# A first loop over x with two tiles, dt behind it, and GpSimd's sums and weight halves on VectorE

### What does this kernel compute?

```python
xn = rms_norm(x, p['norm_mix_g'])
proj = xn @ p['w_in']
q, k, v, gu, gv, z, xbc, dt_raw, gates = jnp.split(proj, _split_points(IN_WIDTHS), axis=-1)
y_a = window_attention(q, k, v, ...)
y_b = spatial_gating(gu, gv, ...)
y_c = ssd_branch(z, xbc, dt_raw, ...)     # depthwise conv of 3 taps on xbc, then a scan over all tokens
...
h = x + merged @ p['w_out']
hn = rms_norm(h, p['norm_ff_g'])
ff = jnp.square(jax.nn.relu(hn @ p['w_ff1'])) @ p['w_ff2']
return h + ff
```

### What was edited?

The loop over x now computes tiles 0 and 1 for each slice; the sums of squares and the dt product follow behind the loop. x has six slots (four as before and two new ones). VectorE adds the squares and makes the whole low half of a weight; GpSimd makes neither. `xo` is made later, from the high and low halves, with the root multiplied in, so that the evacuations of u, q, z, gate and C copy. The order of the first loads is another: both weights come ahead of the second slice. The diff, cut to its core:

```diff
@@ -70,11 +70,11 @@
-NRAW, NPART = 4, 3
+NRAW, NPART, NX = 4, 3, 6
-    nc = bass.Bass("TRN2", target_bir_lowering=False)
+    nc = bass.Bass("TRN2", target_bir_lowering=False, dynamic_dma_scratch_size=1024)
@@ -130,7 +130,7 @@
         bias_row = onehot[0:HEADS]
-        xin, raw, conv = stage, stage[:, 0:2], stage[:, 2:4]
+        raw, conv = stage[:, 0:2], stage[:, 2:4]
@@ -264,6 +265,10 @@
+        def x_slot(k):
+            s = k % NX
+            return stage[:, s, 0:TX] if s < 4 else xin_more[:, s - 4]
+
         def channel(n):
@@ -281,28 +286,23 @@
                         sp.wait_ge(w_low, SPLIT[before] + 1)
-                        sp.wait_ge(w_low_p, SPLIT[before] + 1)
                     elif before >= 0:
                 def load_x(k):
-                    if k >= 4:
-                        sp.wait_ge(x_low, 2 * (k - 3))
-                        sp.wait_ge(squared, k - 3)
-                        sp.wait_ge(xo_ready, k - 3)
-                    sp.dma_start(xin[:, k % 4, 0:TX], a["x_T"][:, k]).then_inc(x_in[k % 4], 16)
+                    if k >= NX:
+                        sp.wait_ge(x_low, 2 * (k - NX + 1))
+                        sp.wait_ge(squared, k - NX + 1)
+                    sp.dma_start(x_slot(k), a["x_T"][:, k]).then_inc(x_in[k % NX], 16)
                 load_x(0)
+                load_w(0)
+                load_w(1)
+                for k in range(1, NX):
+                    load_x(k)
                 sp.dma_start(wdt[:], a["w_dt"]).then_inc(wdt_in, 16)
-                load_w(0)
-                load_x(1)
-                load_x(2)
-                load_x(3)
-                load_w(1)
-                load_x(4)
-                load_x(5)
                 for dst, name in zip((masks, conv_wb, tok_mask), EARLY):
@@ -319,6 +319,7 @@
                         sp.wait_ge(state_read, KD)
+                        sp.wait_ge(own_kept, NALL)
                         sp.wait_ge(unit_full, FIRST["u"] - NALL)
@@ -578,34 +578,41 @@
-                weights_ready(0)
+                def sum_squares(g, bank):
+                    c0, n = GROUPS[g]
+                    pe.matmul(ps[:, bank, 0:n], ONES, total[:, c0:c0 + n], start=True, stop=True).then_inc(root_summed, 1)
+
+                def dt_product(g, bank):
+
+                    out = ps[:, bank, 0:GROUPS[g][1]]
+                    for k in range(KD):
+                        pe.matmul(out[0:64], wdt_s[:, k].rearrange("p i h -> p (i h)"), columns(0, k, g), start=k == 0, stop=False,
+                                  skip_group_check=True)
+                        mm = pe.matmul(out[0:32], wdt_s[:, k, 0], columns(1, k, g), start=False, stop=k == KD - 1, skip_group_check=True)
+                    mm.then_inc(dt_full, 1)
+
                 for k in range(KD):
                     pe.wait_ge(x_low, 2 * k + 2)
-                    for g in range(3):
-                        mm = products(all_bank(0, g)[:, 0:GROUPS[g][1]], 0, k, columns(0, k, g), columns(1, k, g), k == 0, k == KD - 1)
-                        if k == KD - 1:
-                            mm.then_inc(all_full, 1)
-                    pe.wait_ge(wdt_low, 1)
-                    for g in range(3):
-                        bank = ps[:, M[g], 0:GROUPS[g][1]]
-                        pe.matmul(bank[0:64], wdt_s[:, k].rearrange("p i h -> p (i h)"), columns(0, k, g), start=k == 0, stop=False,
-                                  skip_group_check=True)
-                        mm = pe.matmul(bank[0:32], wdt_s[:, k, 0], columns(1, k, g), start=False, stop=k == KD - 1, skip_group_check=True)
-                        if k == KD - 1:
-                            mm.then_inc(dt_full, 1)
-                dense_all(1, 0)
+                    for n in range(2):
+                        if k == 0:
+                            weights_ready(n)
+                        for g in range(3):
+                            mm = products(all_bank(n, g)[:, 0:GROUPS[g][1]], n, k, columns(0, k, g), columns(1, k, g), k == 0, k == KD - 1)
+                            if k == KD - 1:
+                                mm.then_inc(all_full, 1)
+                pe.wait_ge(early_in, 16 * N_EARLY)
                 pe.wait_ge(added, KD - 1)
-                pe.wait_ge(early_in, 16 * N_EARLY)
-                pe.wait_ge(dt_copied, 2)
-                for g in range(2):
-                    c0, n = GROUPS[g]
-                    pe.matmul(ps[:, M[g], 0:n], ONES, total[:, c0:c0 + n], start=True, stop=True).then_inc(root_summed, 1)
-                dense_all(1, 1)
+                sum_squares(0, M[0])
+                sum_squares(1, M[1])
                 pe.wait_ge(root_logged, 1)
-                c0, n = GROUPS[2]
-                pe.matmul(ps[:, M[0], 0:n], ONES, total[:, c0:c0 + n], start=True, stop=True).then_inc(root_summed, 1)
-                pe.wait_ge(dt_copied, 3)
-                dense_all(1, 2)
+                sum_squares(2, M[0])
+                pe.wait_ge(wdt_low, 1)
+                pe.wait_ge(root_logged, 2)
+                dt_product(0, M[1])
+                pe.wait_ge(root_logged, 3)
+                dt_product(1, M[0])
+                pe.wait_ge(dt_copied, 1)
+                dt_product(2, M[1])
@@ -639,7 +646,7 @@
                     if kind == "u" and i == 0:
-                        pe.wait_ge(xo_ready, KD)
+                        pe.wait_ge(xo_ready, 4)
                     for k in range(KD):
@@ -759,25 +766,24 @@
+                act.wait_ge(ready0, 1)
+                act.activation(sq_total[:, 0:1], eps[:], ACT.Square)
                 act.wait_ge(gain_in, 16)
                 for k in range(KD):
-                    act.wait_ge(x_in[k % 4], 16 * (k // 4 + 1))
-                    src = xin[:, k % 4]
+                    act.wait_ge(x_in[k % NX], 16 * (k // NX + 1))
+                    src = x_slot(k)
                     act.activation(xh[:, 0, k], src[:, 0:HALO], ACT.Identity, scale=norm_g[:, 0, k:k + 1]).then_inc(x_high, 1)
                     if k == 0:
-                        act.wait_ge(wdt_in, 16)
-                        act.activation(wdt_s[:, :, 0], wdt[:], ACT.Identity).then_inc(wdt_high, 1)
                         high_half(0)
+                        high_half(1)
                     if k >= 3:
                     act.activation(total[:] if k == 0 else sq[:, k % 2], src[:, 0:TX], ACT.Square).then_inc(squared, 1)
-                    if k == 2:
-                        high_half(1)
-                high_half(2)
-                for g, (c0, w) in enumerate(GROUPS):
-                    act.wait_ge(dt_full, g + 1)
-                    act.activation(dt_raw[:, c0:c0 + w], ps[0:64, M[g], 0:w], ACT.Identity).then_inc(dt_copied, 1)
+                    if k == 5:
+                        act.wait_ge(wdt_in, 16)
+                        act.activation(wdt_s[:, :, 0], wdt[:], ACT.Identity).then_inc(wdt_high, 1)
+                        high_half(2)
                 act.wait_ge(ready0, 2)
@@ -785,6 +791,9 @@
                     act.activation(r[:], r[:], ACT.Exp, scale=-0.5).then_inc(rooted, 1)
+                for g, (c0, w) in enumerate(GROUPS):
+                    act.wait_ge(dt_full, g + 1)
+                    act.activation(dt_raw[:, c0:c0 + w], ps[0:64, M[(1, 0, 1)[g]], 0:w], ACT.Identity).then_inc(dt_copied, 1)
                 high_half(3)
@@ -1004,7 +1013,7 @@
                     dve.wait_ge(w_high, m + 1)
-                    dve.tensor_tensor(w_lo[:, s, 0:6], w_raw[:, n % NRAW, 0:6], w_hi[:, s, 0:6].bitcast(F32), ALU.subtract).then_inc(w_low, 1)
+                    dve.tensor_tensor(w_lo[:, s], w_raw[:, n % NRAW], w_hi[:, s].bitcast(F32), ALU.subtract).then_inc(w_low, 1)
@@ -1048,9 +1057,15 @@
                 dve.wait_ge(gain_in, 16)
+                def add_square(k):
+                    dve.wait_ge(squared, k + 1)
+                    if k > 1:
+                        dve.wait_ge(added, k - 1)
+                    dve.tensor_tensor(total[:], total[:], sq[:, k % 2], ALU.add).then_inc(added, 1)
+
                 for k in range(KD):
-                    src = xin[:, k % 4]
-                    dve.wait_ge(x_in[k % 4], 16 * (k // 4 + 1))
+                    src = x_slot(k)
+                    dve.wait_ge(x_in[k % NX], 16 * (k // NX + 1))
                     dve.wait_ge(x_high, 2 * k + 1)
@@ -1059,12 +1074,12 @@
                         low_half(0)
-                    dve.tensor_scalar(xo[:, k], src[:, OWN0 - 1:OWN0 + OWN + 1], norm_g[:, 0, k:k + 1], None, ALU.mult).then_inc(xo_ready, 1)
-                    if k == 0:
-                        dve.wait_ge(wdt_high, 1)
-                        dve.tensor_tensor(wdt_s[:, :, 1], wdt[:], wdt_s[:, :, 0].bitcast(F32), ALU.subtract).then_inc(wdt_low, 1)
-                    if k == 2:
                         low_half(1)
+                    if k >= 2:
+                        add_square(k - 1)
+                add_square(KD - 1)
+                dve.wait_ge(wdt_high, 1)
```

(50 more changed lines are left out.)

### What does the profiler show before the change?

How to read it: one execution, slowest core, us unless ns; L and a number is a source line. 1 busy time by engine, 2 the same in 40 slices (tenths; PEclk the granted TensorE clock), 3 DMA queues, 4 the chain that set the end, 5 groups by cost and what they waited for, 6 DMA issues and landing times.

```text
span 604.2 us, 11129 instructions; the slowest of 8 cores (596.6 to 604.2 us)
## 1 busy us (share of the span) xinstructions
PE 552.2 (91%) x3738; PEld 528.9 (88%) x3738; DVE 328.4 (54%) x640; ACT 239.4 (40%) x382; POOL 183.6 (30%) x170
## 2 busy tenths in 40 slices
PE   1499998999999996998988969999997999999997
PEld 1389997899999996997877959899997999999997
DVE  3982684444444211626979942353324988865563
ACT  4723514222222134313451447031025777755552
POOL 1940101111111100110101202231015898976663
PEclk9889896999999997999998998999998999999999
DMA  7560111115311127576584595437666777877773
GB/s 207 148 195 35 37 68 37 37 35 88 124 36 36 36 56 219 165 209 201 179 244 138 186 197 166 140 111 252 229 226 208 217 265 246 239 252 236 255 230 99
DMA packets 30787, 94.93 MB, mean 157 GB/s; under 512 B 4275, under 2 KB 9299, under 8 KB 30492
## 3 DMA queue, kind: packets, MB, share of 16 engines
q1 hardware_dynamic: 29628, 87.85, 48.1%
q10 hardware_dynamic: 1104, 6.36, 4.4%
HBM read 93.46 MB, written 2.84 MB: 159 GB/s over the span
## 4 chain that ended last, share of the span: by engine, by line
PE 79%; DMA 6%; DVE 6%; issue 4%; ACT 4%; POOL 1%; DVEq 0%; ACTq 0%; SPq 0%; POOLq 0%
PE ps L357 19%; PE ps L368 16%; PE ps L361 8%; PE ps L362 8%; PE ps L363 8%; PE ps L370 7%; PE ps L424 4%; DMA w_raw<-in_w_tiles 3%; DMA decay<-s_ac_rows 2%; DVE decay L1292 2%; DMA stage<-in_x_T 1%; PE ps L567 1%; PE ps L521 1%; PE ps L409 1%; ACT w_hi L751 1%
## 5 line engine op out<-in xcount | busy, mean ns | idle before, releaser
L1340 POOL TENSOR_TENSOR w_lo<-w_raw,w_hi 128x256 fp32r<-128x256 f32 x80 | 106.3, 1330 | 145.9 <-ACT w_hi L751 145.1
L1007 DVE TENSOR_TENSOR w_lo<-w_raw,w_hi 128x768 fp32r<-128x768 f32 x80 | 89.0, 1113 | 95.8 <-ACT w_hi L751 95.5
L357 PE MATMUL ps<-xo,w_raw 128*128 128x172 f32 (+1 forms) x672 | 111.0, 323 | 9.1 <-DMA w_raw<-in_w_tiles 5.5
L357 PEld LDWEIGHTS ps<-xo,w_raw 128*128 128x128 f32 x672 | 105.4, 199 | 14.9 <-issue 14.7
L751 ACT ACTIVATE w_hi<-w_raw 128x1024 fp32r<-128x1024 f32 x80 | 84.4, 1055 | 69.7 <-PE ps L363 34.8
L368 PE MATMUL ps<-hg,w_hi 128*128 128x344 f32 x256 | 70.9, 358 | 3.4 <-POOL w_lo L1340 3.4
L361 PE MATMUL ps<-xh,w_hi 128*128 128x428 f32 x128 | 48.5, 379 | 24.4 <-POOL w_lo L1340 13.5
L368 PE MATMUL ps<-hidden,w_hi 128*128 128x344 f32 x256 | 69.3, 353 | 0.0
L370 PE MATMUL ps<-hg,w_lo 128*128 128x172 f32 x256 | 62.6, 245 | 0.0
L370 PE MATMUL ps<-hidden,w_lo 128*128 128x172 f32 x256 | 61.9, 242 | 0.0
L368 PEld LDWEIGHTS ps<-hg,w_hi 128*128 128x128 f32 x256 | 49.1, 192 | 3.9 <-issue 3.8
(11 more groups left out here) (226 smaller groups left out, 918.5 us busy)
## 6 DMA issues: line engine op xcount, KB each, us to landing
w_raw<-in_w_tiles SPq DMA_DIRECT2D x146, 512.0 KB, 4.8
stage<-in_x_T SPq DMA_DIRECT2D x8, 518.0 KB, 5.6
decay<-s_ac_rows ACTq DMA_DIRECT2D x8, 516.0 KB, 6.6
s_bias_rows<-s_bias_row ACTq DMA_DIRECT2D x1, 2048.0 KB, 15.8
grown<-s_ac_rows SPq DMA_DIRECT2D x2, 688.0 KB, 16.4
w_mix_sb<-in_w_mix SPq DMA_DIRECT2D x1, 1204.0 KB, 10.5
bias<-s_bias_rows SPq DMA_DIRECT2D x1, 1026.0 KB, 7.8
x_res<-in_x_T SPq DMA_DIRECT2D x1, 688.0 KB, 6.7
```

Source lines behind the costliest of these rows:

```text
L357: return pe.matmul(out, w_raw[:, n % NRAW, k], x, start=first, stop=last)
L1007: dve.tensor_tensor(w_lo[:, s, 0:6], w_raw[:, n % NRAW, 0:6], w_hi[:, s, 0:6].bitcast(F32), ALU.subtract).then_inc(w_low, 1)
L1340: pool.tensor_tensor(w_lo[:, s, 6:8], w_raw[:, n % NRAW, 6:8], w_hi[:, s, 6:8].bitcast(F32), ALU.subtract).then_inc(w_low_p, 1)
```

### How fast was the old version?

| quantity | value |
|---|---|
| time, median of 2 runs | 607.71 us (605.51 to 609.92) |
| the profiled execution's own time, and its span | 605.75 us, 604.2 us |
| spans of the 8 cores in it | 596.6 to 604.2 us |
| PE busy, of the span | 552.2 us (91%) |
| VectorE, ScalarE, GpSimd busy | 328.4 us (54%), 239.4 us (40%), 183.6 us (30%) |
| PE busy in 0 to 15, 15 to 30, 30 to 45, 45 to 60 us | 1.48, 7.40, 14.53, 15.00 us |
| granted TensorE clock in the same stretches | 1.00, 0.89, 0.88, 1.00 of full |
| low half of a weight, 128x768 on VectorE | 80 times, mean 1,113 ns |
| low half of a weight, 128x256 on GpSimd | 80 times, mean 1,330 ns |
| the same on VectorE in 455 to 515 us (ff1) | 26 times, mean 1,174 ns, idle before them 1.8 us |

### Did it help?

New time over old: 0.984, so faster.

The changed kernel takes 597.97 us (median of 11 runs, the lowest 595.14) against 608.71 us (median of 10 runs, the lowest 605.51) for the kernel before. The ratio of the two is 0.984 with a 95% interval of 0.981 to 0.987: about 10 us or 1.6% faster, within 2%.

What follows compares the result with a forecast made beforehand. TensorE, busy 91% of the span, was taken as the bound, so only idle time and repeats could give: 8 us at the start, perhaps another 1 us, the rest even; 598.5 us predicted, range 592 to 604.

Steps and rivals of the forecast that it cites:

- The stretch and its end: Loop over x: GpSimd's sums stretch VectorE operations, costing TensorE 8.1 us; after the change VectorE needs about 2.7 us per slice.
- The last slice: End of the loop over x: VectorE splits the last x slice into its halves near 32 to 33 us.
- The start of tile 2: Behind the loop, sums of squares and dt product: tile 2 starts near 48.5 us instead of 56.3, 8 us earlier.
- The further 1 us: At the start: the root and both evacuations lie under the dt product, which may save another 1 us.
- Whose gain it is: Loop over x: TensorE has two tiles for each slice, 8 x 2 x 1.42 = 22.7 us from about 12.6 us.
- The rest of the kernel: From tile 2 on: order nearly the old one, copies gain little, VectorE's 0.1 to 0.3 us more on 80 tiles hidden.
- The strongest way to the other side: In ff1 VectorE limits at 2.25 us a tile, 32 tiles lose up to 13 us: 612 us; no separate chance given.

### Why was the prediction right?

The forecast was 598.5 us, within 2%; measured were 597.97 us. The main cause of the outcome is that VectorE adds the squares of x instead of GpSimd. That alone brings the start of tile 2 forward by 8.3 us; it is the first weight tile behind the loop over x, the sums of squares and dt, and here the start of the kernel is over. In the kernel before, GpSimd's sums (8.68 us for three back to back) stretched VectorE's operations on the x slices from 0.65 and 0.84 us to 2.76 and 3.02 us, and TensorE waited for them. With that one part done alone in the kernel before, tile 2 started at 48.6 us instead of 56.9 us, as early as with the whole change (49.0 us), and the time was 0.984 of before, though only to within 0.965 to 1.003; the median span of the cores was 8.2 us shorter than before on the same chip (591.7 against 599.9 us), where the whole change made it 10.3 us shorter (590.5 against 600.8 us, on another chip). With GpSimd's sums put back into the changed kernel, tile 2 started at 52.9 us and the kernel took 599.2 to 604.0 us. With tile 0 and dt in the loop again and all else changed, the ratio to before was 0.985 against 0.980, the intervals overlapping.

The mechanism of the stretch and its place were forecast rightly. That the total came so near is in part luck: the prediction shared the gain out wrongly between the two parts, two terms of its sum missed in opposite directions, and two later stretches of the kernel that it took as even moved by 2 and 3 us against each other.

Point by point:

- The stretch and its end. The prediction took 0.6, 0.8 and 1.3 us for a slice on VectorE, 2.7 us together. It measured 0.66, 0.84 and 1.23 us, which overlap to 2.49 us. Right. The Trainium skill, SBUF — State Buffer, "Who interferes with whom", says that a VectorE instruction with two SBUF inputs contends with a GpSimd instruction that reads SBUF, that the shared port pair is an exclusive lock, and that the order of issue decides who blocks. The trace agrees: with the sums put back, the stretched operations of 2.4 to 3.0 us each took about as long as one sum, 2.74 us, though they differ in size (428 and 608 columns).
- The last slice. It was to be split near 32 to 33 us and was at 35.7 us (median of the cores, 32.9 to 36.7 us). This step failed, as a wait was missing from it: ScalarE makes the high half of weight tile 2 between slices 5 and 6 and waits 2.0 to 4.7 us for its load. With that high half moved behind the loop the last slice was split at 31.0 us and tile 2 started at 46.8 us instead of 49.0 us.
- The start of tile 2. 48.5 us was forecast and 49.0 us measured; 56.3 us was read for before and 56.9 us found as a median. The sum came out by two errors that nearly cancel. The loop was to end at 37.5 us (its terms add up to 12.6 + 22.7 + 2 = 37.3 us) and the sums of squares began at 39.2 us, as the wait for weight tile 2 was not in it: without that wait they began at 36.9 us. Behind it, the sums of squares and the wait for the logarithm were put at 3.5 us and took 49.0 - 39.2 - 7.7 = 2.1 us. The dt product, put at 7.7 us, took 7.7 us. The further 1 us that the root and the evacuations under the dt product might save was not seen: at tile 2 the gain was 7.9 us.
- Whose gain it is. The prediction gave the second tile in the loop the same weight as the sums, by counting TensorE's work from 12.6 us on. The runs showed otherwise: the two parts fill the same waits. VectorE's sums alone gave 8.3 us at tile 2; the changed kernel with GpSimd's sums gave 4.0 us; the whole change gave 7.9 us. Once the slices came in time, tile 0 and dt in the loop, with tile 1 behind, lost little against two tiles with dt behind: tile 2 at 50.9 us against 47.9 us in two executions on one chip, of which 0.9 us was lost ahead of the first product.
- The rest of the kernel. It was taken as even. From tile 2 to the first u tile it lost 1 to 2 us (164.6 and 163.5 us in two executions, 162.4 us before). In the three kernels in which GpSimd makes a quarter of the low halves this stretch took 162.0 to 162.7 us, in the seven executions in which VectorE makes all of them 163.5 to 164.6 us: there VectorE's 1.22 us for 1,024 columns stands in front of the evacuations that TensorE waits for (4.2 us of waits on one core, 2.8 us on the same core with the halves shared). From u to ff1 it gained 3 to 4 us (231.8 and 230.5 us against 234.9 us). Some 1.2 us of them are the first product of ff1: it waited 2.7 to 2.8 us, on most cores for GpSimd's quarter, in the three kernels with shared low halves, and 1.1 to 1.6 us in the kernels without. For the rest, sharing the low halves again gave 235.0 us and the root on the evacuations 233.0 us, but a kernel with neither undone (tile 1 and dt behind the loop) also gave 234.6 us; one execution of each can't settle it, and that stays open.
- The strongest way to the other side, VectorE becoming the limit in ff1, did not come: its low half of 1,024 columns took 1,223 ns against 1,174 ns for 768 columns beside GpSimd's quarter before (over all 80 tiles 1,224 against 1,113 ns, where the prediction had 100 to 300 ns more), and another operation of each ff1 tile fell from 440 to 339 ns. So VectorE had 1.223 + 0.339 + 0.332 = 1.89 us of work for a tile, less than the 1.94 us before, and ff1 to the end took 144.3 us against 145.2 us.

### What carries over to other kernels?

Where two engines disturb each other, read the length of one operation with the neighbour idle and with it busy, in the same trace: 0.85 and 3.02 us for the same operation told more than any busy share. Work that is moved to the engine that was being blocked can make that engine faster, as here: seven sums more, and slices 3 and 7 were split 7 to 8 us earlier (22.2 and 33.0 us with that part alone, 30.1 and 40.4 us before). And if a change has two parts that fill the same wait, count the wait once, and try each part alone; the larger rewrite may add little to the small one, here 2 us to 8 us.

### What did the runs show of the hardware?

- A VectorE operation of 0.66 or 0.85 us that met GpSimd's running sum took 2.4 to 3.0 us. The two engines fell into step: two operations of VectorE cost two sums of GpSimd, 26.14 - 20.50 = 5.64 us for a slice whose two operations take 20.21 - 18.87 = 1.34 us undisturbed. GpSimd's sum of 1,036 columns took 13.70 / 5 = 2.74 us in such a stretch, VectorE's 1.23 us. Smaller operations fare worst: the copy of 174 columns went from 0.30 to 2.44 us.
- The disturbance works both ways. In ff1, GpSimd's subtraction of 172 columns took 750 ns in the kernel before, where it also made its quarter of the low halves, and 1,087 ns in the changed kernel, where it makes none:

```profile
L1398 POOL TENSOR_TENSOR hidden<-ff_t,hidden 128x172 fp32r<-128x172 f32 x22 | 16.5, 750 | 1.2 <-ACT hidden L990 1.0
```

```profile
L1400 POOL TENSOR_TENSOR hidden<-ff_t,hidden 128x172 fp32r<-128x172 f32 x23 | 25.0, 1087 | 24.6 <-ACT hidden L999 24.6
```

- What decides in that case is when the subtraction starts. On core 1, from 430 us on in the changed kernel, all 32 of them start while VectorE has a low half in work and take 1,093 ns; before (from 440 us on), 9 of 32 did, with 1,139 ns, and the eight that started with VectorE idle took 554 ns. Less work for GpSimd made each piece slower; it cost nothing here, as no wait of TensorE from there to the end was for it.
- Waits in the loop cost clock as well. Between 10 and 40 us the granted clock was 0.83 to 0.94 on the cores of the kernel before and 1.00 on all eight once VectorE added the squares in it; with tile 0 alone in the loop and dt and tile 1 behind it, 0.83 to 0.94; with the whole change 1.00 on seven cores and 0.94 on the slowest. After a wait of 6.75 us in the kernel before, matmuls of 428 columns started 0.36 us apart for some 3 us, and then 0.20 us apart, the paces of the lower and the higher level. An estimate from the mean of 0.90 before: up to 30 x (1 - 0.90) = 3 us of the start's gain is clock that came back.
